# A pool of 13 single parts for the expert weights, three heavy slabs first, and one-expert token gathers

**Trace summary.** How to read it: one execution, slowest core, us unless ns; L and a number is a source line. 1 busy time by engine, 2 the same in 40 slices (tenths; PEclk the granted TensorE clock), 3 DMA queues, 4 the chain that set the end, 5 groups by cost and what they waited for, 6 DMA issues and landing times.

```text
span 1581.5 us, 22127 instructions
## 1 busy us (share of the span) xinstructions
PE 1513.8 (96%) x9087; PEld 1149.0 (73%) x9087; DVE 935.2 (59%) x946; ACT 747.0 (47%) x910; POOL 128.6 (8%) x89
## 2 busy tenths in 40 slices
PE   5999999999999989999998999999999999999997
PEld 2778887777777867788877776676676676666764
DVE  3554599765444564557996763556555555464554
ACT  4534744454333464356345643544444445444444
POOL 2100133200000011003420000000000000000000
PEclk7999999999999999999999999999999999999999
DMA  9875444458776357654443769999999999999993
GB/s 387 354 299 213 160 161 167 167 221 314 281 275 240 131 203 277 241 201 163 170 160 120 303 247 423 421 421 421 421 420 421 421 420 421 421 420 421 421 421 128
DMA packets 56854, 470.35 MB, mean 297 GB/s; under 512 B 6528, under 2 KB 6896, under 8 KB 9392
## 3 DMA queue, kind: packets, MB, share of 16 engines
q1 hardware_dynamic: 54288, 461.27, 73.5%
q0 software_dynamic: 2464, 7.63, 1.3%
HBM read 464.68 MB, written 4.19 MB: 296 GB/s over the span
## 4 chain that ended last, share of the span: by engine, by line
PE 77%; DMA 12%; ACT 5%; DVE 4%; issue 2%; POOL 0%; POOLq 0%; DVEq 0%; SPq 0%; ACTq 0%
PE ps L1402 19%; PE ps L1404 18%; PE ps L1403 18%; DMA ring<-in_w_ff 10%; PE ps L1883 6%; PE ps L1371 3%; PE ps L1901 2%; ACT w_hi L1057 2%; DVE ring_lo L2502 2%; DMA ring<-in_w_in 1%; PE ps L1611 1%; PE ps L1478 1%; PE ps L1513 1%; PE ps L1863 1%; PE ps L1420 1%
## 5 line engine op out<-in xcount | busy, mean ns | idle before, releaser
L2502 DVE TENSOR_TENSOR ring_lo<-ring,w_hi 128x2048 fp32r<-128x2048 f32 x161 | 367.1, 2291 | 153.5 <-ACT w_hi L1057 153.3
L1402 PE MATMUL ps<-ring_lo,h_both 128*128 128x512 f32 x936 | 372.1, 398 | 0.9 <-DVE ring_lo L2418 0.6
L1057 ACT ACTIVATE w_hi<-ring 128x2048 fp32r<-128x2048 f32 x161 | 307.4, 1909 | 56.3 <-PE ps L1404 29.5
L1011 ACT ACTIVATE ring_lo<-ring 128x2048 fp32r<-128x2048 f32 x90 | 172.3, 1916 | 158.4 <-PE ps L1404 144.0
L2418 DVE TENSOR_TENSOR ring_lo<-ring,ring_lo 128x2048 fp32r<-128x2048 f32 x74 | 169.1, 2288 | 117.6 <-ACT ring_lo L1011 116.9
L1404 PE MATMUL ps<-ring_lo,h_both 128*128 128x512 f32 x592 | 230.7, 390 | 0.0
L1403 PE MATMUL ps<-ring_lo,h_both 128*128 128x512 f32 x592 | 230.6, 390 | 0.0
L1402 PEld LDWEIGHTS ps<-ring_lo,h_both 128*128 128x128 f32 x936 | 176.3, 188 | 45.6 <-issue 9.9
L1883 PE MATMUL ps<-ring,x_light 128*64 128x256 f32 x1408 | 161.7, 382 | 0.0
L1404 PE MATMUL ps<-w_hi,h_both 128*128 128x512 f32 x352 | 137.5, 391 | 0.0
L1403 PE MATMUL ps<-w_hi,h_both 128*128 128x512 f32 x352 | 137.3, 390 | 0.0
(11 more groups left out here) (396 smaller groups left out, 2049.8 us busy)
## 6 DMA issues: line engine op xcount, KB each, us to landing
ring<-in_w_ff SPq DMA_DIRECT2D x294, 1024.0 KB, 13.5
ring<-in_w_in SPq DMA_DIRECT2D x35, 2048.0 KB, 8.8
u<-in_w_mod SPq DMA_DIRECT2D x20, 2048.0 KB, 9.2
ring<-in_w_br SPq DMA_DIRECT2D x6, 2048.0 KB, 8.5
ring<-in_w_o SPq DMA_DIRECT2D x4, 2048.0 KB, 7.9
ring<-in_w_mod SPq DMA_DIRECT2D x3, 2048.0 KB, 12.6
u<-in_w_mod SPq DMA_DIRECT2D x2, 1024.0 KB, 21.4
ring<-in_w_in SPq DMA_DIRECT2D x2, 1024.0 KB, 18.0
```

Source lines behind the costliest of these rows:

```text
L1011: A(hi, ring[s][:, half * UNIT:(half + 1) * UNIT], ACT.Copy).then_inc(mix_hi, 1)
L1057: A(part_hi(p, n), part_place(p, n), ACT.Copy).then_inc(hi_ready[p], 1)
L1402: mm(out, a_hi, b_lo, start=start, stop=False, skip_group_check=True)
L2502: V.tensor_tensor(part_lo(p, n), part_place(p, n), part_hi(p, n).bitcast(F32), ALU.subtract)\
```

**Old kernel.**

- median of 3 runs: 1583.7 us (1582.43 to 1584.41)
- profiled execution: 1583.3 us, span 1581.5 us
- PE, DVE, ACT busy: 96%, 59%, 47% of the span
- moved: 470.35 MB, mean 297 GB/s
- experts' steps: about 900 to 1565 us of the span

**Reference program.**

```python
def swiglu(h, w_gu, w_down):
    a, b = jnp.split(h @ w_gu, 2, axis=-1)
    return (jax.nn.silu(a) * b) @ w_down

def moe(h, w_router, w_gu, w_down):
    logits = (h @ w_router).astype(F32)
    top_v, top_i = lax.top_k(logits, TOP_K)
    top_w = jax.nn.softmax(top_v, axis=-1)
    gate = jnp.sum(jax.nn.one_hot(top_i, N_EXPERTS, dtype=F32) * top_w[..., None], axis=-2).astype(h.dtype)
    out = jnp.zeros_like(h)
    for e in range(N_EXPERTS):
        out = out + gate[..., e:e + 1] * swiglu(h, w_gu[e], w_down[e])
    return out
```

**Modification.**

`LEAD` goes from 4 to 3: three heavy slabs lead, four light ones follow, and the fourth heavy slab is step 7; from step 8 on the order is as before, as is the work of each slab. The gather of the light tokens and the ranking's work on DVE move one step earlier with it.

The slots and the extra slab give way to 13 places for single parts: the 9 of the ring, two beside (`mod_slab`, `BESIDE`), `br` and `wide`. `PART_ORDER` is the order of requests: parts 0 and 1 of slabs 0 to 2, part 2 of slabs 0 to 2, all three parts of the heavy slab of step 7, then the rest by step. `PART_PLACE` gives each part the place whose occupant PE is done with first; places 9 and 10 take parts only for work before step 22, since the output rows then lie over their low halves. SP waits for that one occupant.

The tiles for the tokens of a pair are gone. Positions 2 and 3 are gathered each by itself into the tile that position 0 or 1 has left: 16 pieces `tokens` of four matmuls of 128 columns, position 2 at steps 23, 33, 35, 37 and position 3 at steps 45, 55, 57, 59. `tokens` (the choice of the tile) and `gather_pair` fall away. The diff, cut to its core:

```diff
-LEAD, EXTRA = 4, SLOTS
+LEAD = 3
...
-    pairs = [("pair", k, v) for k in range(KD) for v in range(2)]
+    third, fourth = ([("tokens", p, k) for k in range(KD)] for p in (2, 3))
     place(LEAD, ("half", 4, 0), ("half", 4, 1), ("gates", 4), ("turn", 2), ("turn", 3), ("gates", 2))
-    place(14, *pairs[:8])
...
-    place(30, *pairs[8:])
+        if done == 4:
+            place(SEQ.index((0, NFS - 1)) + 1, *third)
+        if done == 5:
+            place(SEQ.index((1, NFS - 1)) + 1, *fourth)
...
+def part_order():
+
+    order = [(p, s) for s in range(SLOTS) for p in range(2)] + [(2, s) for s in range(SLOTS)]
+    early = next(s for s in range(LEAD, NSLAB) if SEQ[s][0] < HEAVY)
+    order += [(p, early) for p in range(3)]
+    for s in range(SLOTS, NSLAB + 1):
+        if s < NSLAB and s != early:
+            order += [(0, s), (1, s)]
+        order += [(2, d) for d in DOWNS[s] if d >= SLOTS and d != early]
+    return order
...
+BESIDE, GATES_PLACE, OPEN = (9, 10), 11, 13
...
+            fit = [at for at in held if (at not in BESIDE or done[part][0] < DOWN_AT[FINISH[0]])
+                   and not (at == GATES_PLACE and part == (2, NSLAB - 1))]
+            at = min(fit, key=lambda v: done[held[v]])
+            before = held[at]
...
-            for p in range(NPART):
-                load_part(p, NFS + EXTRA)
-            for s in range(EXTRA + 1, NSLAB + 1):
-                if s < NSLAB:
-                    load_part(0, NFS + s, occupant(NFS + s) + 1)
-                    load_part(1, NFS + s, occupant(NFS + s) + 1)
-                for d in DOWNS[s]:
-                    if d > EXTRA:
-                        load_part(2, NFS + d, down_count(occupant(NFS + d)))
+            for p, s in PART_ORDER[NPART * SLOTS:]:
+                _, _, before = PART_PLACE[p, s]
+                if before is not None:
+                    q, o = before
+                    sp.wait_ge(part_used[q], (NFS + o + 1, turn(NFS + o), down_count(NFS + o))[q])
+                load_part(p, NFS + s)
...
-                elif kind == "pair":
-                    ins = gather_pair(out, a, which[2])
+                elif kind == "tokens":
+                    ins = gather(out, a % 2, which[2])
```

More of the change, by code:

```diff
@@ L159, in expert_pieces, with part_places @@
         place(DOWN_AT[done] + SCATTER, *pieces)
-    place(30, *pairs[8:])
+        if done == 4:
+            place(SEQ.index((0, NFS - 1)) + 1, *third)
+        if done == 5:
+            place(SEQ.index((1, NFS - 1)) + 1, *fourth)
     return at
 PIECE_AT = expert_pieces()
+def part_order():
[7 more added lines that the diff above has]
+    return order
+PART_ORDER = part_order()
+BESIDE, GATES_PLACE, OPEN = (9, 10), 11, 13
+def part_places():
+    done = {(2, d): (s, 2) for s in range(NSLAB + 1) for d in DOWNS[s]}
+    done.update({(p, s): (s, p) for s in range(NSLAB) for p in range(2)})
+    opening = [3 * s + p for s in range(SLOTS) for p in range(2)] + [3 * s + 2 for s in range(SLOTS)] + list(range(9, OPEN))
+    places, held, count = {}, {}, [0] * OPEN
+    for part in PART_ORDER:
+        if opening:
+            at, before = opening.pop(0), None
+        else:
+            fit = [at for at in held if (at not in BESIDE or done[part][0] < DOWN_AT[FINISH[0]])
+                   and not (at == GATES_PLACE and part == (2, NSLAB - 1))]
+            at = min(fit, key=lambda v: done[held[v]])
+            before = held[at]
+        places[part] = (at, count[at], before)
+        count[at] += 1
+        held[at] = part
+    return places
+PART_PLACE = part_places()
 PIECES = [piece for s in sorted(PIECE_AT) for piece in PIECE_AT[s]]
@@ L220, in program @@
         h_hi, h_lo = h_both[:, 0], h_both[:, 1]
-        (wide,), (odd_hi,) = shared([("wide", 2 * D)], [("odd_hi", 2 * D)])
+        (wide,), (wide_lo,) = shared([("wide", 2 * D)], [("wide_lo", 2 * D)])
         xn = wide.rearrange("p (g c) -> p g c", g=2)
@@ L245, in program @@
         mod_slab = u[:, 7 * D:11 * D]
-        extra_lo = [eo_hi, eo_lo]
+        beside, beside_lo = [mod_slab[:, 0:UNIT], mod_slab[:, UNIT:2 * UNIT]], [eo_hi, eo_lo]
         ght = "p (g h t) -> p g h t"
@@ L269, in program @@
         eo_hi, eo_lo = (v.rearrange("p (e c) -> p e c", e=2) for v in (eo_hi, eo_lo))
-        (br_,), (odd_lo,) = shared([("br", 2 * D)], [("odd_lo", 2 * D)])
-        extra, extra_lo = [mod_slab[:, 0:UNIT], mod_slab[:, UNIT:2 * UNIT], br_], extra_lo + [odd_lo]
-        odd_hi, odd_lo = (v.rearrange(gkt, g=2, k=KD) for v in (odd_hi, odd_lo))
+        (br_,), (br_lo,) = shared([("br", 2 * D)], [("br_lo", 2 * D)])
+        places = [r[:, p * UNIT:(p + 1) * UNIT] for r in ring for p in range(NPART)] + beside + [br_, wide]
+        places_lo = [r[:, p * UNIT:(p + 1) * UNIT] for r in ring_lo for p in range(NPART)] + beside_lo + [br_lo, wide_lo]
         br = br_.rearrange("p (b g c) -> p b g c", b=2, g=2)
@@ L602, in slab_slot, with place_at @@
         def slab_slot(n):
-            return (n + DENSE_AT) % SLOTS if n < NFS else (n - NFS - (n - NFS > EXTRA)) % SLOTS
-        def occupant(n):
-            return n - SLOTS - (n - NFS <= EXTRA + SLOTS)
+            return (n + DENSE_AT) % SLOTS
+        def place_at(p, n):
+            return NPART * slab_slot(n) + p if n < NFS else PART_PLACE[p, n - NFS][0]
         def part_place(p, n):
-            return extra[p] if n == NFS + EXTRA else ring[slab_slot(n)][:, p * UNIT:(p + 1) * UNIT]
+            return places[place_at(p, n)]
         def part_lo(p, n):
-            return extra_lo[p] if n == NFS + EXTRA else ring_lo[slab_slot(n)][:, p * UNIT:(p + 1) * UNIT]
+            return places_lo[place_at(p, n)]
         def part_loaded(p, n):
[L620 to L626, removed]
+            at = place_at(p, n)
+            earlier = n // SLOTS if n < NFS else PART_PLACE[p, n - NFS][1]
+            if at < NPART * SLOTS:
+                slot, part = divmod(at, NPART)
+                if n >= NFS:
+                    earlier += dense_loads[slot]
+                return part_in[part][slot], 16 * (earlier + 1 + (part == NPART - 1))
+            if at < NPART * SLOTS + SLOTS:
+                s = at - NPART * SLOTS
+                return slab_in[s], 16 * (mix_loads[s] + earlier + 1)
+            return mod_in, 16 * (len(MOD_ORDER) - SLOTS + earlier + 1)
         def piece_count(*piece):
@@ L649, in light_picks @@
             return slice(at, at + P)
-        def tokens(e):
-            return (odd_hi, odd_lo) if (e // 2) % 2 else (h_hi, h_lo)
         def gather_bank(k):
@@ L659, in program @@
         GU, TURN, CORNER = 6, 7, 3
-        over_loads = 16 * (dense_loads[0] + sum(s != EXTRA and slab_slot(NFS + s) == 0 for s in range(NSLAB)))
+        over_loads = 16 * (dense_loads[0] + sum(at == 0 for at, _, _ in PART_PLACE.values()))
         @block.sync
@@ L1125, in read_piece @@
                 else:
-                    ins = A(tokens(2)[piece[2]][:, :, a, :], out.rearrange("p (e m) -> p e m", e=2), ACT.Copy)
+                    ins = A(h_both[:, :, a % 2, piece[2], :], out.rearrange("p (v m) -> p v m", v=2), ACT.Copy)
                 ins.then_inc(piece_read, 1)
@@ L1629, in gate_up_tile @@
                 r = rows[t]
-                a_hi, a_lo = (h_hi, h_lo) if n < NFS else tokens(position(n))
+                a_hi, a_lo = h_hi, h_lo
                 if n == NFS and p == 1:
@@ L1738, in gather @@
                 return ins
[L1740 to L1744, removed]
             def first_gather(k, v, g):
```

**After the run.** Change in run time: -0.53%.

The changed kernel takes 1574.2 us (median of 5 runs, 1573.46 to 1575.35), the kernel before beside it 1582.4 (1581.95 to 1584.41): a ratio of 0.9947, with a 95% interval from 0.9935 to 0.9959. That is 8.2 us less, where 8.5 was forecast.

The account below looks back on a forecast made before the run. The experts' phase was taken to alternate between transfers and PE. Transfers -11.0; PE -12.0 + 3.5 = -8.5; the later, PE, decides: 1583.7 - 8.5 = 1575.2 us (chance 0.62), range 1571.5 to 1580.5.

Parts of the forecast that it names:

- Transfers 11.0 us earlier: After the opening: transfers run 11.0 us earlier, 8.5 from the shorter hole plus 2.5 from one more opening request.
- The hole: SP's gap between requests after 925.33 us, waiting for the first light slab's place; to shrink from 14.5 to about 6.0 us.
- the extra opening request: One more request, for the 13th place (wide), goes out at 904.2 us once the ranking is known: 2.5 us won.
- Can that lead be kept?: Data landed before it is wanted: 9.2 us of queue plus 5.0 from two more places, 14.2, holds the 11.0.
- What PE gets back, 12.0 us: Waits at the light step's transpose after 1060 us: 17 of 20 go, 11.0 us, plus 1.0 for the modelled end.
- The ranking one slab earlier, at nothing: VectorE's ranking and choice of light tokens move one slab earlier; costed at nothing, at most 6.9 us once.
- Token gathers, 3.5 us: In eight heavy steps, 16 one-expert pieces at 0.45 us replace pair pieces at 0.23: 3.5 us more PE work.
- PE, with the transfers some 2.5 us ahead: What is late next: PE from about 930 us to the end, with transfers some 2.5 us ahead.
- Cheap gathers: Rival 1: token gathers cost no more than pairs, PE wins 12.0, transfers hold it at 11.0: 1572.7 us; chance 0.09.
- Places run out: Rival 2: two of 13 places retire at step 22, 5.0 us of lead lost, PE waits again: 1577.7 us; chance 0.15.
- The lead does not form: Rival 3: the request behind the hole waits for something else, transfers win only 2.5 us: 1581.2 us; chance 0.09.
- slower: Rival 4: gathers on PE eat the whole 12.0 us gain; at 0.30 us a matmul, 1587.2 us; chance 0.05.

**Why the prediction held, and where a step of it missed.**

- **What bounds the kernel before: right.** Transfers in most of the phase; doubling the pair gathers cost nothing there.
- **Transfers 11.0 us earlier: right in size.** The last weights land at 1542.9 us instead of 1555.7; less the 2.1 us that the profile after was ahead at 905 us, that is 10.7. The hole is 5.9 us where about 6.0 was forecast. No run takes the extra opening request (2.5 us) away by itself; the lead at step 11 is 10.7 us in both runs without it (nine and ten places) and 12.5 and 13.3 with it (13 and eleven).
- **Why the hole shrinks: only half the cause.** I put it on heavy slab 3 no longer standing ahead of the first light slab. That is one way to a hole of 5.9 us, as the run with nine places shows, which has the new order and uses the early slab's places only once. The run with four heavy slabs ahead shows another that the pool brings by itself: two of the three places of the early slab, and a ring place, are filled again while that slab is computed. The new order of steps is not what the gain needs: without it the ratio is 0.9953 against 0.9946 with it.
- **"Can that lead be kept?": the step that failed.** I counted 9.2 us of standing queue as lead that nine places could hold, and 5.0 us for two more. Nine hold 2.3 us at step 17 and 0.6 at step 21, and with them nearly all of the gain is gone (0.9986). What carries the lead are the places beyond nine, for which I had allowed 5.0 of 14.2 us. The forecast came out because 13, later 11, are enough; the working did not show that they would be, so here it held by luck.
- **What PE gets back, 12.0 us: right.** 1.7 us in three waits stay, 0.6 each (0.8 assumed), and 11.7 in 17 are gone; with the 0.06 a wait of the modelled end that is 12.7.
- **The ranking one slab earlier, at nothing: right.** PE's waits from 905 to 1060 us are the same in both profiles, 1.7 us in two and 0.8 in one.
- **Token gathers, 3.5 us: right.** A piece takes 0.39 us, assumed 0.45; its step is 0.43 longer, where a pair piece made it 0.23 longer (8.88 against 8.42 here and 8.39 in the earlier trace rows), so 16 x 0.20 = 3.2. The first of the four is followed after 0.057 us, the others after 0.110 to 0.113. The Trainium skill ("TensorE: Matmul & The Clock Gate", LDWEIGHTS) has columns / 1.2 ns for a weight load, by estimate 107 ns for 128. The trace's 0.113 is close to that, and each of these matmuls brings new weights.
- **The sum.** PE's steps: -12.7 + 3.2 = -9.5, and the two profiles differ by 9.4 there; 8.5 was forecast. The medians differ by 8.2, with an interval of 6.5 to 10.3 us.
- **"PE, with the transfers some 2.5 us ahead": right in order, the margin too large.** It is 0.8 us at the last heavy slab.
- **The sign that missed.** I wrote that the rate would fall in places while PE has no wait. It hardly does: the slices stand at 417 to 422 GB/s, and the one clear dip, 406 GB/s from 1100 to 1110 us with no wait of PE, is short. A pair without pieces is shorter for PE than for the transfers, so most of the lead is spent instead of growing until the transfers have to pause. The pauses do come once PE is slower (403 GB/s with every token gather done twice).
- **The rivals.** Cheap gathers: no, a piece takes 0.39 us where that rival needs 0.23, and even at half the work only 1 us is won. Places run out: not with 13, later 11 (the lead is 8.8 us at step 21 and 9.6 at step 27), but that is what happens with nine, ten and the pair gathers. The lead does not form, and slower: no.

**What to carry to other kernels.**

Where two engines' steps and a flat transfer rate lie within some per cent of each other, ask for the lead in us at each step and watch it grow and shrink: a part's landing against the start of its first use tells in one number how far either side is from deciding. Do not count the time that requests stand in a full queue as lead that can be had: with nine places the rate fell to 358 GB/s while first parts landed 6 to 8 us after their requests, and it was back only when they took over 10. Count the buffers and try with fewer: here the tenth and the eleventh went with 2.5 to 3.4 us of lead each. And undo each part of a change alone: here the pool with the gathers that make room for it brings nearly the whole gain without the new order of steps, to which the forecast gave most of it.

**What the runs showed of the hardware.**

- At the same place in two executions, behind the same wait of 1.88 us for ScalarE, four matmuls took 2.07 us in one profile (from 357.60) and 1.20 in the other (from 357.76): the granted clock in the stretch was 0.79 and 1.00. Two such places made 2.1 us one way and 1.6 the other between the two profiles.
- 128 x 128 matmuls with new weights are followed after 0.110 to 0.113 us, but the first behind a 512-column matmul after 0.057.
- In the run with nine places, the one in-order queue of 1.05 MB requests gave 358 GB/s (960 to 1000 us) where the first parts of steps 13 and 15 landed 6.2 and 7.8 us after their requests, and 423 GB/s (1000 to 1040 us) where those of steps 17 to 21 took 10.2 to 11.9.
